# All eight column groups of the second modulation summed in the gates' stage

## The chip, the cores and the metric

The kernel runs on all 8 NeuronCores of one Trainium2 chip. Each core owns 64 of the 512 latent tokens and computes everything that those tokens need, so the cores don't talk to each other. The metric is the device time of the slowest core, in microseconds (us), and the median over several runs.

## The reference

One layer of a hybrid backbone: an adaLN modulation of the latent and the context tokens, one input projection, two groups of heads in parallel (a gated linear recurrence, and differential attention with rotary positions), an output projection, and a mixture of single-neuron experts. What matters here is the modulation. Its vector has six parts of 2048 columns, each a sum over the 2048 entries of SiLU(c):

```python
sh1, sc1, g1, sh2, sc2, g2 = jnp.split(c_act @ w_ada[l] + b_ada[l], 6, axis=-1)
h = rmsnorm(x, norm1_g[l]) * (1.0 + sc1) + sh1
parts = jnp.split(h @ w_in[l], IN_SPLITS, axis=-1)
...
x = x + g1 * (jnp.concatenate([hg_lat, da_lat], axis=-1) @ w_out[l])
x = x + g2 * peer(rmsnorm(x, norm2_g[l]) * (1.0 + sc2) + sh2, ...)
```

The first two parts (sh1, sc1) are needed at once, before the input projection. The other four, 8192 columns, are not read before the output projection, near the middle of the program. These four are called the second modulation here: a matrix of 2048 by 8192 in float32, 67 MB, that each core reads in full.

## The kernel before, in words

The program has five stages one after the other, each a block in which every engine has its own written-out list of instructions; a block ends when all engines have come to its end. The stages are the opening (first modulation, norm, `h`), the gates' stage (`gates_and_weights`), the keys' stage (`keys_and_weights`), the weighted sums, and the output with the experts.

**Units.** The input projection of the gates and the keys is cut into 24 units of 128 columns (one head each). A unit's weights come in one transfer of 1 MB (`load_unit`, line 81), ScalarE splits off a high part (`split_high`, line 88), VectorE the low part (`split_low`, line 96), and TensorE multiplies them with the tokens in four quarters (`quarter_of_unit`, line 102). A quarter is one step of the written-out order. The opening does two units, the gates' stage 16 (units 2 to 17, 64 steps), the keys' stage 6 (units 18 to 23, 24 steps). In the gates' stage two units make one head of the recurrence, so that a head takes eight steps: four quarters of a unit that also has the context tokens ("maj"), four of one that has not ("min").

**The gates' stage, step by step.** With `h, o = divmod(b, 8)` for step `b`: at `o == 0` ScalarE applies the sigmoid to the finished head (`take_min`), VectorE bounds it (`floors`), splits the next unit and, on even heads, collects the last pair's results; at `o == 1` VectorE scans (`scans`) and ScalarE makes exponentials; at `o == 4` VectorE splits a unit again and multiplies the query (`decayed_query`); at `o == 5` TensorE needs that query (`far`, line 812), and on odd heads VectorE prepares operands for `levels`, which TensorE runs at the end of `o == 7`. Beside this runs the light work: 48 transfers of 512 KB (`light`), one or two in each of the steps 0 to 43, each multiplied by TensorE at the end of its step (`light_unit`, line 787). Two buffers hold them.

**The second modulation.** Its 8192 columns are cut into eight groups of 1024, and a group into 16 transfers of 512 KB (128 entries of SiLU(c) by 1024 columns). VectorE multiplies each by its entries of SiLU(c) and adds it to an accumulator: one product. After 16 products it adds the bias; then TensorE sums the accumulator over the partitions in two halves, and ScalarE copies each half and stores it. The class `Wide` (line 134) holds the pattern: how many products there are in each step of a group, the last two entries (always 0) being the steps of the two sums. Two buffers hold the transfers, so that transfer `i` waits for product `i - 2`:

```python
if i >= len(st):
    sp.wait_ge(z["acc"], 17 * ((i - len(st)) // KT) + (i - len(st)) % KT + 1)
sp.dma_start(st[i % len(st)][:], dram["w_ada2"][self.first + j, kt]).then_inc(st_in[i % len(st)], 16)
```

The gates' stage has five of the eight groups, spread over twelve steps each (60 of its 64 steps); the keys' stage has three, over eight steps each (all of its 24).

**The queues.** All transfers from memory are issued by SyncE (SP), in the order in which they are written, and each wait there holds up what stands behind it. In the gates' stage SP's list for step `b` is: the light transfer of step `b + 1`, at `q == 1` the unit after next, then the modulation transfers of step `b + 1` (lines 519 to 525). On VectorE the products of a step stand at the end of that step's list (line 778), behind everything named above; in the keys' stage one product stands ahead of the softmax weights and the others behind them (lines 1037 to 1043).

**The keys' stage.** For each of eight keys: TensorE rotates it (`rotated`), VectorE and GpSimd combine it with sines and cosines (`sines`, line 981; line 923), one step later TensorE makes scores, VectorE takes maxima, ScalarE exponentials, VectorE the weights (`maxima`, `weights`), and a further step later TensorE turns the weighted block (`turned`).

Of the kernel before, what the change touches and what calls it, by code (L numbers as in the profile page):

```python
# [35 lines left out]
D = 2048  # L36
# [16 lines left out]
WIDE = 1024  # L53
# [398 lines left out]
LIGHT_STAGES = 2  # L452
LIGHTS_AT = [2] * 4 + [1] * (8 * (LIGHT_GROUPS - 1))
LIGHTS_AT += [0] * (GATE_STEPS - len(LIGHTS_AT))
WIDE_GATES = Wide(0, 5, (2, 2, 2, 2, 2, 2, 1, 1, 1, 1, 0, 0))


def lights_at(b):
    return range(sum(LIGHTS_AT[:b]), sum(LIGHTS_AT[:b + 1])) if b < GATE_STEPS else range(0)


FOLD_AT = {b + 1: l // 8 for b in range(GATE_STEPS) for l in lights_at(b) if l % 8 == 7}
TURNED = [event for b in range(GATE_STEPS) for event in [("fold", FOLD_AT.get(b))] * (b in FOLD_AT) + [("sum",) + s for s in WIDE_GATES.summed_at(b)]]


def gates_and_weights(nc, k, dram):

    with ExitStack() as ctx:  # L468
        sb = lambda n, s, d=F32: ctx.enter_context(nc.sbuf_tensor(n, s, d))
        sem = lambda n: k.semaphore(nc, n, passing=True)  # L470
        kz, wide = k.z, WIDE_GATES
        own, light = sb("h_own", [P, KT, OWN]), [sb(f"light{s}", [P, LIGHT]) for s in range(LIGHT_STAGES)]
# [379 lines left out]
KEY_STEPS = 4 * (HEAD_UNITS - GATE_UNITS)  # L852
KEYS = 4
ROTATED_AT = {2: 0, 4: 1, 6: 2, 9: 3, 13: 4, 17: 5, 21: 6, 24: 7}
WIDE_KEYS = Wide(WIDE_GATES.groups, 3, (3, 3, 3, 3, 2, 2, 0, 0))
assert WIDE_GATES.groups + WIDE_KEYS.groups == 4 * D // WIDE


def keys_and_weights(nc, k, dram):

    with ExitStack() as ctx:
        sb = lambda n, s, d=F32: ctx.enter_context(nc.sbuf_tensor(n, s, d))
        sem = lambda n: k.semaphore(nc, n, passing=True)
        kz, wide = k.z, WIDE_KEYS
        key = [k.keep] + [sb(f"da_key{s}", [P, TOK]) for s in range(1, KEYS)]
# [1017 lines left out]
```

## Time and profile before

| what | us |
|---|---|
| median of 3 runs | 1546.64 (1542.11 to 1564.18) |
| the profiled execution | 1539.7 |
| its span, slowest core (core 2) | 1538.2 |
| spans of the 8 cores | 1520.0 to 1538.2 |
| TensorE busy | 912.9 (59%) |
| VectorE busy | 760.7 (49%) |
| ScalarE busy | 296.2 |
| GpSimd busy | 401.9 |

The span runs from the first instruction to the last. A busy share is an average over five stages with different limits. The transfers moved 371.42 MB, in the mean 241 GB/s; the last third of the program is fetching expert rows at some 340 GB/s.

### The profile page before, as it was taken

What the parts mean: (1) busy time and instruction counts of PE and PEld (TensorE: products, weight loads), DVE (VectorE), ACT (ScalarE), POOL (GpSimd) and SP (SyncE); (2) the same over time, 40 slices, a digit from 0 to 9 for tenths busy, and PEclk for the clock granted to TensorE, in tenths of its full rate; (3) what the DMA queues carried; (4) which work ended last, traced back from release to release, by engine and by line L of the source; (5) the groups of instructions that cost most, each with busy time, mean ns of one, the idle gap of its engine ahead of it and who ended that gap; (6) DMA issues with size and microseconds to landing.
All of it is one profiled execution on the core that took longest, in us unless ns stands there. A gap on an engine that the chain in (4) does not pass through costs nothing. (4 is left out here: it accounts for less than half of the span.)

```text
span 1538.2 us, 13860 instructions; the slowest of 8 cores (1520.0 to 1538.2 us)
## 1 busy us (share of the span) xinstructions
PE 912.9 (59%) x4506; PEld 623.7 (41%) x4506; DVE 760.7 (49%) x935; ACT 296.2 (19%) x455; POOL 401.9 (26%) x317
## 2 busy tenths in 40 slices
PE   1597578888898968598774999998820000000005
PEld 0154445555656756467553788862310000000001
DVE  4432235464545653455451120002259988677786
ACT  4212323333323432121112222111100000000001
POOL 0112320212114102111000000000136768687650
PEclk9688689989998979788885989898865555555555
DMA  8997287575857360655452444669999999999994
GB/s 266 341 339 248 92 279 264 183 246 195 276 189 249 122 227 28 206 177 189 139 159 96 158 170 161 208 223 335 344 332 343 334 341 340 339 341 336 341 341 160
DMA packets 78775, 371.42 MB, mean 241 GB/s; under 512 B 9816, under 2 KB 16792, under 8 KB 50096
## 3 DMA queue, kind: packets, MB, share of 16 engines
q1 hardware_dynamic: 56784, 228.41, 44.2%
q0 software_dynamic: 18432, 134.23, 25.6%
q10 hardware_dynamic: 3488, 7.90, 1.3%
q8 instruction: 37, 0.61, 0.2%
q14 instruction: 34, 0.28, 0.1%
HBM read 360.51 MB, written 9.99 MB: 241 GB/s over the span
## 5 line engine op out<-in xcount | busy, mean ns | idle before, releaser
L1527 PE MATMUL p_rows<-x_own,twice_identity 64*64 64x512 f32 x8 | 7.8, 1080 | 354.6 <-DVE h L1659 354.6
L1407 POOL DMA_INDIRECT ring<-in_u,expert x64 | 116.0, 1812 | 353.2 <-PE p_rows L1478 286.7
L119 PE MATMUL p_unit<-h_hi,unit_high 128*128 128x512 f32 x384 | 176.5, 460 | 18.9 <-PEq L468 6.8
L1624 DVE SCALAR_TENSOR_TENSOR mod_scale<-ring,h 128x2048 f32<-128x2048 f32 x64 | 146.7, 2293 | 34.5 <-DMA ring<-in_u,expert 29.4
L120 PE MATMUL p_unit<-h_lo,unit_high 128*128 128x512 f32 x384 | 162.0, 422 | 0.0
L121 PE MATMUL p_unit<-h_hi,unit_low 128*128 128x512 f32 x384 | 160.9, 419 | 0.0
L1407 POOL DMA_INDIRECT ring<-in_v,expert x64 | 145.6, 2275 | 51.3 <-DVE mod_gate L1659 19.8
L176 DVE SCALAR_TENSOR_TENSOR mod_acc<-ada,c_act,mod_acc 128x1024 f32<-128x1024 f32 x75 | 100.7, 1343 | 105.7 <-DMA ada<-in_w_ada 103.4
L1527 PEld LDWEIGHTS p_rows<-x_own,twice_identity 64*64 64x64 f32 x8 | 1.1, 202 | 360.2 <-issue 360.2
L119 PEld LDWEIGHTS p_unit<-h_hi,unit_high 128*128 128x128 f32 x384 | 81.3, 212 | 85.5 <-issue 70.6
L99 DVE TENSOR_TENSOR unit_low<-unit_raw,unit_high 128x2048 fp32r<-128x2048 f32 x24 | 55.7, 2323 | 105.6 <-ACT unit_high L93 105.6
L1659 DVE SCALAR_TENSOR_TENSOR h<-ring,expert_weight,h 128x2048 f32<-128x2048 f32 x36 | 84.7, 2352 | 21.3 <-DMA ring<-in_v,expert 21.0
L120 PEld LDWEIGHTS p_unit<-h_lo,unit_high 128*128 128x128 f32 x384 | 80.9, 211 | 16.5 <-issue 2.0
L121 PEld LDWEIGHTS p_unit<-h_hi,unit_low 128*128 128x128 f32 x384 | 79.4, 207 | 19.0
L795 PE MATMUL p_m<-light,h_own 128*64 128x512 f32 x192 | 58.8, 693 | 45.6 <-DMA light<-in_w_light 45.4
L545 POOL TENSOR_SCALAR kept_head<-kept_head 128x704 f32<-128x704 f32 x8 | 7.0, 880 | 278.1 <-ACT decayed_maj L611 278.1
L127 PE MATMUL p_unit_context<-h_hi,unit_high 128*128 128x256 f32 x256 | 73.3, 286 | 3.4 <-ACT da_key L934 3.4
L128 PE MATMUL p_unit_context<-h_lo,unit_high 128*128 128x256 f32 x256 | 73.4, 287 | 0.0
L129 PE MATMUL p_unit_context<-h_hi,unit_low 128*128 128x256 f32 x256 | 73.4, 287 | 0.0
L1659 DVE SCALAR_TENSOR_TENSOR mod_gate<-ring,expert_weight,mod_gate 128x2048 f32<-128x2048 f32 x25 | 58.8, 2354 | 22.4 <-DMA ring<-in_v,expert 22.4
L257 POOL TENSOR_TENSOR squares<-h_hi,h_lo 128x768 f32<-128x768 f32 x16 | 30.2, 1886 | 151.5 <-PE p_scores L426 78.9
L1478 PE MATMUL p_rows<-ring,mix 128*64 128x512 f32 x256 | 63.7, 654 | 3.8 <-DMA ring<-in_w_out 2.3
(290 smaller groups left out, 1701.2 us busy)
## 6 DMA issues: line engine op xcount, KB each, us to landing
ada<-in_w_ada SPq DMA_DIRECT2D x80, 512.0 KB, 5.0
ada_stage<-in_w_ada SPq DMA_DIRECT2D x32, 1024.0 KB, 14.1
unit_raw<-in_w_head SPq DMA_DIRECT2D x24, 1024.0 KB, 8.2
light<-in_w_light SPq DMA_DIRECT2D x48, 512.0 KB, 6.5
value_weights<-in_w_iv SPq DMA_DIRECT2D x32, 512.0 KB, 4.7
ring<-in_w_out SPq DMA_DIRECT2D x16, 1024.0 KB, 7.2
ring<-in_w_query SPq DMA_DIRECT2D x16, 1024.0 KB, 30.8
ada_0b<-in_w_ada SPq DMA_DIRECT2D x24, 512.0 KB, 4.1
```

The source lines that it names most:

```text
L119: mm(dst, hi[:, w], tok(k.h_hi, kt), start=kt == 0, stop=False)
L120: mm(dst, hi[:, w], tok(k.h_lo, kt), start=False, stop=False)
L121: last = mm(dst, lo[:, w], tok(k.h_hi, kt), start=False, stop=kt == KT - 1)
L127: mm(ctx, hi[:, w], k.h_hi[:, kt, SEQ:TOK], start=kt == 0, stop=False)
L128: mm(ctx, hi[:, w], k.h_lo[:, kt, SEQ:TOK], start=False, stop=False)
L129: last = mm(ctx, lo[:, w], k.h_hi[:, kt, SEQ:TOK], start=False, stop=kt == KT - 1)
L176: v.scalar_tensor_tensor(acc[:], w[:], c, acc[:], ALU.mult, ALU.add).then_inc(z["acc"], 1)
L795: last = mm(M[side, :], own[:, kt], light[l % LIGHT_STAGES][:, t * 512:(t + 1) * 512], start=kt < 2, stop=kt >= KT - 2)
L1407: nc.gpsimd.indirect_dma_start(ring[row_place(n)][:], None, dram[table], bass.IndirectOffsetOnAxis(expert[:, pick:pick + 1], 0)).then_inc( ...
L1478: last = mm(A[side, cols(g)], whole[:, kt], ring[slot(n)][:, t * 512:(t + 1) * 512], start=kt < 2, stop=kt >= KT - 2)
L1624: v.scalar_tensor_tensor(products[:], ring[row_place(pick)][:], 1.0, h2[:], ALU.mult, ALU.mult, accum_out=pre[:, pick:pick + 1]).then_inc( ...
L1659: v.scalar_tensor_tensor(acc[:], row[:], w, acc[:], ALU.mult, ALU.add).then_inc(z["y"], 1)
```

## The change

The pattern of the gates' stage becomes the one that the keys' stage had (eight steps for a group), and it gets all eight groups, that is all 64 steps. The keys' stage gets none; its buffers for them stay allocated and unused.

```diff
-WIDE_GATES = Wide(0, 5, (2, 2, 2, 2, 2, 2, 1, 1, 1, 1, 0, 0))
+WIDE_GATES = Wide(0, 4 * D // WIDE, (3, 3, 3, 3, 2, 2, 0, 0))
...
-WIDE_KEYS = Wide(WIDE_GATES.groups, 3, (3, 3, 3, 3, 2, 2, 0, 0))
+WIDE_KEYS = Wide(WIDE_GATES.groups, 0, (3, 3, 3, 3, 2, 2, 0, 0))
```

With `D = 2048` and `WIDE = 1024`, `4 * D // WIDE` is 8. So 48 transfers of 512 KB (25.2 MB) with their products, three bias additions, six sums and six stores move from the keys' stage to the gates' stage; the total of work is the same. In the gates' stage a group now begins with each head and its last product stands in the head's step `o == 5`, its sums in `o == 6` and `o == 7`.

## Rows read from the trace of the kernel before

**Rows 1.** The page, its first line.
```profile
span 1538.2 us, 13860 instructions; the slowest of 8 cores (1520.0 to 1538.2 us)
```

**Rows 2.** Busy time by window: stretch, length, engines, clock, DMA share, GB/s.
```profile
191.00:613.00 422.00, 355.54 (x1730) 254.01 (x1731) 214.10 (x313) 138.36 (x202) 83.80 (x148) 0.90 0.61 206
620.00:831.00 211.00, 162.82 (x734) 123.97 (x734) 98.01 (x106) 31.73 (x50) 25.24 (x18) 0.84 0.48 157
...
620.00:689.00 69.00, 54.01 (x240) 41.59 (x240) 36.35 (x41) 10.40 (x15) 10.78 (x8) 0.83 0.62 207
```

**Rows 3.** The page's groups: busy, mean ns, idle before and its releaser.
```profile
L795 PE MATMUL p_m<-light,h_own 128*64 128x512 f32 x192 | 58.8, 693 | 45.6 <-DMA light<-in_w_light 45.4
```

**Rows 4.** TensorE's waits, gates' stage: total us, times, longest.
```profile
PE p_r L820 <- DVE query_decayed L725: 13.1, 2, 12.3
```

**Rows 5.** VectorE's waits, gates' stage.
```profile
DVE mod_acc L176 <- DMA ada<-in_w_ada: 103.4, 40, 7.8
```

**Rows 6.** TensorE's waits, keys' stage.
```profile
PE p_scores L1061 <- POOL rope_key L923: 26.5, 6, 11.4
PE p_t L1069 <- DVE weigh L1003: 10.4, 3, 3.9
```

**Rows 7.** Landing of line 163's transfers: gates' stage to 490 us, then keys' stage.
```profile
DMA to landing us min/median/max: 3.5/5.4/9.6
...
DMA to landing us min/median/max: 3.4/4.2/6.4
```

**Rows 8.** Timeline, gates' stage: start us, length, engine, line, idle before.
```profile
191.82 0.77 PE L119 MATMUL p_unit<-h_hi,unit_high 128*128 128x512 f32 x1 [6.40 <-PEq L201]
...
205.44 1.20 DVE L173 TENSOR_SCALAR mod_acc<-ada,c_act 128x1024 f32<-128x1024 f32 x1 [1.08 <-DMA ada<-in_w_ada]
...
361.01 1.02 PE L810 MATMUL p_t<-mod_acc,ones 128*1 128x512 f32 x2
...
371.99 0.75 DVE L173 TENSOR_SCALAR mod_acc<-ada,c_act 128x1024 f32<-128x1024 f32 x1
...
581.16 2.43 DVE L180 TENSOR_TENSOR mod_acc<-mod_acc,mod_bias 1x1024 f32<-1x1024 f32 x1 [0.17 <-DVE mod_acc L176]
...
591.34 1.02 PE L810 MATMUL p_t<-mod_acc,ones 128*1 128x512 f32 x2
```

**Rows 9.** Timeline, keys' stage: first product and bias of its groups one and three.
```profile
633.09 0.75 DVE L173 TENSOR_SCALAR mod_acc_b<-ada_0b,c_act 128x1024 f32<-128x1024 f32 x1 [0.17 <-DVE softmax_weights L1024]
...
680.07 1.21 DVE L180 TENSOR_TENSOR mod_acc_b<-mod_acc_b,mod_bias_b 1x1024 f32<-1x1024 f32 x1 [0.17 <-DVE mod_acc_b L176]
...
760.68 0.75 DVE L173 TENSOR_SCALAR mod_acc_b<-ada_0b,c_act 128x1024 f32<-128x1024 f32 x1
...
803.14 1.21 DVE L180 TENSOR_TENSOR mod_acc_b<-mod_acc_b,mod_bias_b 1x1024 f32<-1x1024 f32 x1 [0.53 <-DVE mod_acc_b L176]
```

**Rows 10.** Timeline, keys' stage: TensorE's steps and ScalarE's last copy.
```profile
620.07 0.77 PE L119 MATMUL p_unit<-h_hi,unit_high 128*128 128x512 f32 x1 [6.76 <-PEq L468]
...
686.77 1.02 PE L1061 MATMUL p_scores<-rope_key,query_blocks 128*128 128x512 f32 x2
...
688.15 1.02 PE L1075 MATMUL p_m<-mod_acc_b,ones 128*1 128x512 f32 x2
...
751.60 1.45 PE L1069 MATMUL p_t<-weigh,exp 128*128 128x64 f32 x12
...
753.92 0.50 PE L119 MATMUL p_unit<-h_hi,unit_high 128*128 128x512 f32 x1
...
758.21 0.40 PE L119 MATMUL p_unit<-h_hi,unit_high 128*128 128x512 f32 x1
...
762.85 0.79 PE L119 MATMUL p_unit<-h_hi,unit_high 128*128 128x512 f32 x1
...
812.50 1.45 PE L1069 MATMUL p_t<-weigh,exp 128*128 128x64 f32 x12
...
831.40 0.49 ACT L949 ACTIVATE attention_weights<-p_t 128x384 f32<-128x384 f32 x1 [3.89 <-PE p_t L1069]
```

## The prediction

> **What bounds the kernel now.** I read the span first, then cut it into stages by window, then asked in the two stages that the change touches who waits for whom, and last followed single stretches in the timeline. The profiled execution took 1539.7 us, 1.5 beyond its span of 1538.2 [rows 1] and 7 below the median of 1546.6; I work out a difference against the profiled execution and add it to the median. The gates' stage is 422 us long and the keys' stage 211; neither has an engine that is always busy: VectorE works 214 of 422 us and 98 of 211, and the transfers fill 0.61 and 0.48 of the DMA engines [rows 2]. So both are chains of waits. In the gates' stage TensorE idles 45.6 us for light transfers [rows 3] and 13.1 for the decayed query [rows 4], while VectorE idles 103.4 us, 40 times, for the modulation's own transfers [rows 5]. The reader should see here that VectorE's idle time is no free room for products: most of it is the product stream waiting for itself, because only two buffers are in flight. In the keys' stage TensorE waits 26.5 us for rotated keys and 10.4 for softmax weights [rows 6], both of which stand behind products in VectorE's list.
>
> **What the change removes (keys' stage).** All products and sums leave, and what is left is TensorE's own work if each attention chain fits into a step. A bare step is 758.21 - 753.92 = 4.3 us, 24 of them 103. A head adds its scores (686.77 to 688.15, 1.4), its turning (1.45) and its rotation (762.85 - 758.21 less a bare step, 0.35), 3.2, eight times 26 [rows 10]. The opening matmul takes 0.77 us where a running one takes 0.40, so a first quarter at the lower clock level costs some 3 us more. From 812.50 to the end of the last copy (831.40 + 0.49) are 19.4 us; without two turnings and a head's other matmuls (counted above) and without one sum and its copy (1.6) 13 stay. Together 145, which is 66 less than 211. The other bound counts only the named waits and the six sums at 1.0 us: 26.5 + 10.4 + 6 = 43 [rows 6, 10]. I take 60, nearer to the upper one, because the granted clock in this stage was 0.84 of full speed against 0.90 in the gates' [rows 2], and a step after a wait runs at the lower level, so that a wait removed gives back more than its length. **Term: -60.** The stores, the key loads and the unit loads come no later than before, since SP's list there only gets shorter; next late in this stage is the last key's chain at its end, which stays.
>
> **What it adds (gates' stage).** A group now starts with each head and ends in it, and the head can't end before its group: sum 0 stands in TensorE's step 6, sum 1 in step 7, and the next head's sigmoid waits for that step. So a head becomes one serial loop of three parts.
>
> First, from the end of sum 1 to the next first product: 361.01 + 1.02 to 371.99, 10.0 us [rows 8], filled by the store's copy, the sigmoid, the bounds and a split, all ahead of the products in VectorE's list.
>
> Second, the product phase, first product to end of the bias. The same pattern ran three times in the keys' stage, the second time between the other two: 633.09 to 681.28, 48.2 us, and 760.68 to 804.35, 43.7 [rows 9]. What sets it is the two buffers: two products per landing and product, a landing being 4.2 us in the median there. In the gates' stage up to 490 us, where light transfers share SP's list, it was 5.4 [rows 7]. Two of the 16 transfers are already in, seven pairs remain, so the dearer landing gives 7 x 1.2 = 8.4 on top of the mean 46, that is 54.4. On the other side the new head moves 24 transfers of 512 KB and two of 1 MB, 14.7 MB, in some 71 us, 207 GB/s, just the rate of the first keys' group [rows 2], which took 48.2. I take 51 for the heads with light work and 46 for the two without. VectorE's own work inside the phase (scans, a split) I cost at nothing beyond it: the keys' groups carried maxima, sines and a split in the same place; if that cover is thinner, 4 us a head are added.
>
> Third, from the end of the bias to the end of sum 1: 583.59 to 592.36, 8.8 us [rows 8], with TensorE at the lower clock after its wait, as it will be in each head now; a light unit's matmuls add 58.8 / 48 = 1.2 [rows 3].
>
> So a head with light work takes 10.0 + 51 + 10.0 = 71, and one without 10.0 + 46 + 8.8 = 65. The first head has 205.44 - 191.82 = 13.6 in place of 10.0 [rows 8]. Sum: 74.6 + 5 x 71 + 2 x 65 = 560 against 422. **Term: +138.** Queued behind the waiting transfers is the light transfer of the next step, since SP waits for each third transfer until a product of its own step is done; TensorE then waits for the light transfers in the early steps and for the query in step 5, whose VectorE instruction now stands behind twelve products. These waits lie inside the product phase and add nothing to it, but they are the first to show. The unit loads stand three steps ahead of their split, at 9 us a step far enough.
>
> The rule of the Trainium skill that speaks here is in "DMA: Bandwidth & Descriptors", section "Anatomy of one DMA": a transfer costs some 2.0 us and its bytes at 436 GB/s, 3.2 us for 512 KB as an estimate from that page. By it the phase would be seven times 1 us shorter than in the keys' stage, 39 us, and the whole change about -10 us. The trace disagrees, since its median landings are 4.2 and 5.4, and even its shortest 3.4 [rows 7].
>
> **The sum.** -60 + 138 = +78 us: 1539.7 becomes 1618 and the median of 1546.6 becomes **1624 us**. With every unknown at its cheap end (phase 43.7 throughout, a third part of two sums and one bare step at full clock, 6.3, keys -66) heads take 61 and 60, the first 65, and the gates' stage 490: +2 us, 1549. With the dear ends (phase 54.4 and 4 more, 48.2 without lights and 4 more, keys -43) they take 78 and 71, the first 82: 614, and +149 us, 1696.
>
> **The rivals.** (a) *VectorE's idle time takes the products in, and it gets faster.* If TensorE still led in every head, the heads would keep their 52 us, six more sums would add 6, and the time would be 1546.6 - 60 + 6 = 1493. It decides in step 5: the twelfth product must be done before TensorE reaches `far`, at most 33 us into the head (six steps of 4.3 with a light unit's 1.2). For it: VectorE is half idle [rows 2], and `far` waited for its query only twice [rows 4]. Against it: twelve products at 46/16 = 2.9 us, behind an opening of 10.0, end after 45 us. Page "Perfetto Trace Analysis" of the Trainium skill, section "Optimization Strategy", would favour this case, since it counsels to interleave regimes whose most-contended engine differs. The trace bears it out little, because here no engine is contended and the wait is a loop. Chance 6%.
>
> (b) *Only bytes count.* If the stream stretched the stage just by the added 25.2 MB at the 340 GB/s that the last third of the program reaches, the gates would grow by 74 us, and the time would be 1546.6 + 74 - 60 = 1561, within 2%. For it: transfers fill only 0.61 of the DMA engines. Against it: a latency loop doesn't run at full rate, as the keys' groups show (207 GB/s at best). With the cheap ends above this makes 14%.
>
> (c) *Lights and products hold each other up.* With the phases at their dear ends and the keys' stage giving 60, the heads take 78 and 71, and the time is 1546.6 + 192 - 60 = 1679. For it: TensorE lost 45.6 us to light transfers already [rows 3], and SP's wait will stand ahead of each. Against it: the light transfer is wanted a step later and sum 0 waits for the group anyway. Chance 12%.
>
> That the change doesn't do what it says is excluded: the pattern's 64 steps are just the stage's, and all eight groups have a place.
>
> **How the numbers follow.** 68% for the loop of 71 us (1580 to 1660), 12% for (c), 14% for (b) and the cheap ends, 6% for (a). The range runs from 1570 to 1672: below it lie (a) and half of (b), above it half of (c), about 2 in 10. Two per cent, about what a measurement of this kernel tells from no change, is 31 us: faster than 1516 has 6%, within 1516 to 1578 13%, slower 81%.
>
> **What would show it.** In the changed profile the gates' stage should be some 560 us with heads of about 70, sum 0 (L810) waiting for the bias (L180) in nearly every head, `far` (L820) waiting for the query in nearly every head with 5 to 20 us each, and light waits (L795) well over 45.6 us. VectorE's wait for the modulation's transfers should be 165 us or more (103.4 for 80 products, now 128). The keys' stage should be 145 to 155 us with no wait for rotated keys beyond the last head's. I am wrong if the heads stay under 60, which would mean that the landing shortened to its minimum or that the phase overlaps the head's opening; or if the keys' stage keeps waits that had other causes than products.

## The result and the profile after

The changed kernel takes **1630.61 us** (median of 4 runs, 1617.12 to 1637.03). Four runs of the kernel before gave 1545.74 (1542.11 to 1564.18). The ratio is **1.0546, 95% interval 1.0452 to 1.0640**: slower by 5.5%, some 85 us, where 78 were forecast. In some runs of the kernel before and of the variants below the cores of one die run some per cent longer at a lower granted clock; these runs are left out of all ratios and, from here on, of the medians. The profiled execution of after has a span of 1634.0 us on core 7, 96 above that of before [rows 1].

The page after, its first line and two groups (columns as in [rows 3]):

```profile
span 1634.0 us, 13865 instructions; the slowest of 8 cores (1602.2 to 1634.0 us)
...
L176 DVE SCALAR_TENSOR_TENSOR mod_acc<-ada,c_act,mod_acc 128x1024 f32<-128x1024 f32 x120 | 166.7, 1389 | 169.6 <-DMA ada<-in_w_ada 166.7
...
L795 PE MATMUL p_m<-light,h_own 128*64 128x512 f32 x192 | 71.3, 830 | 115.5 <-DMA light<-in_w_light 115.5
```

TensorE's idle time for light transfers rose from 45.4 [rows 3] to 115.5 us, and VectorE's for the modulation's transfers from 103.4 [rows 5] to 166.7. Neither engine got more instructions over the whole program, and in the gates' stage both became idler, VectorE by little. The next view is busy time by window on core 7, the gates' stage and then the keys' stage to just short of its end (columns as in [rows 2]):

```profile
191.00:768.00 577.00, 406.07 (x1740) 279.53 (x1739) 280.98 (x366) 139.85 (x206) 82.52 (x148) 0.79 0.58 194
771.00:931.00 160.00, 151.17 (x710) 124.75 (x710) 32.82 (x55) 28.36 (x44) 24.18 (x18) 0.78 0.16 50
```

The gates' stage went from 422 to 577 us. VectorE does 281 us of work in it against 214 [rows 2], still just half the time. TensorE's 406 us against 355.5 go with a lower granted clock, 0.79 against 0.90; no run holds the clock fixed, so what it adds to a head isn't told apart. The DMA engines' share fell from 0.61 to 0.58 although 25.2 MB more go through: they are not the limit. From the first matmul of the gates' stage to the first of the keys' stage the eight cores took 420 to 434 us before and 569 to 583 after, 150 more in the mean. From its first matmul to the end of ScalarE's last copy the keys' stage lasts 146 us on core 5, 160 on core 2 and 163 on core 7, where it was 206 to 213. On core 2, the slowest before, +149 and -52 make 97, where its spans are 93 apart; the medians of the timed runs are 85 apart.

How the loop of a head looks is best seen in VectorE's timeline of core 7 in head 2 of the eight, counted from 0, with TensorE's two sums ahead and behind (start, length, instruction, idle time before it):

```profile
345.53 1.21 PE L810 MATMUL p_t<-mod_acc,ones 128*1 128x512 f32 x2
...
351.98 0.53 DVE L691 TENSOR_SCALAR kept_head<-kept_head 128x64 f32<-128x64 f32 x2 [15.76 <-ACT kept_head L599]
...
354.48 2.29 DVE L99 TENSOR_TENSOR unit_low<-unit_raw,unit_high 128x2048 fp32r<-128x2048 f32 x1 [1.14 <-ACT unit_high L93]
...
359.34 0.90 DVE L749 TENSOR_REDUCE recurrence_weights<-masked 64x64 f32<-64x448 f32 x1 [0.17 <-DVE masked L746]
360.17 0.73 DVE L173 TENSOR_SCALAR mod_acc<-ada,c_act 128x1024 f32<-128x1024 f32 x1
...
382.31 2.67 DVE L176 SCALAR_TENSOR_TENSOR mod_acc<-ada,c_act,mod_acc 128x1024 f32<-128x1024 f32 x2 [5.51 <-DMA ada<-in_w_ada]
387.84 1.28 DVE L176 SCALAR_TENSOR_TENSOR mod_acc<-ada,c_act,mod_acc 128x1024 f32<-128x1024 f32 x1 [2.86 <-DMA ada<-in_w_ada]
...
410.93 1.21 DVE L180 TENSOR_TENSOR mod_acc<-mod_acc,mod_bias 1x1024 f32<-1x1024 f32 x1 [0.17 <-DVE mod_acc L176]
...
417.31 1.02 PE L810 MATMUL p_t<-mod_acc,ones 128*1 128x512 f32 x2
```

The three parts of the forecast lie one behind the other: from the end of sum 1 to the first product 13.4 us (bounds, split, the last pair's results), from there to the end of the bias 52.0 (each product waits for its transfer), and to the end of the next sum 1 another 6.2. The first row of VectorE shows the other half of the loop: for 15.8 us it had nothing to do, because the head's sigmoid waits for TensorE's last step, which stands behind sum 0, and stands behind the copy of sum 1 in ScalarE's own list. Over the stage this wait is the second largest of VectorE; its waits on core 7 (total us, times, longest):

```profile
DVE mod_acc L176 <- DMA ada<-in_w_ada: 166.7, 76, 6.3
DVE kept_head L691 <- ACT kept_head L599: 87.9, 7, 15.8
```

The second came 7 times in eight heads. In the profile of before it came 3 times, but there VectorE waited for ScalarE's split of a unit instead, a wait that is 8.0 us in after; the same view of before, gates' stage, core 2:

```profile
DVE unit_low L99 <- ACT unit_high L93: 64.5, 11, 18.2
DVE kept_head L691 <- ACT kept_head L599: 26.0, 3, 15.0
```

So VectorE waits behind ScalarE for about as long as before (90.5 and 95.9 us together). What is new is the place: the wait now stands at the end of a head, behind its products, and is part of the circle.

### The profile page after: what moved, and what is told of

It reads as the page before. It is cut to its first block and busy times, and to the rows that moved or that the text cites. A ratio compares the mean times of both kernels' runs of the same rounds, so it can differ in the third digit from the quotient of the medians.

```text
span 1634.0 us, 13865 instructions; the slowest of 8 cores (1602.2 to 1634.0 us)
## 1 busy us (share of the span) xinstructions
PE 944.6 (58%) x4506; PEld 644.8 (39%) x4506; DVE 760.0 (47%) x935; ACT 296.8 (18%) x455; POOL 396.6 (24%) x317
## 5 line engine op out<-in xcount | busy, mean ns | idle before, releaser
L176 DVE SCALAR_TENSOR_TENSOR mod_acc<-ada,c_act,mod_acc 128x1024 f32<-128x1024 f32 x120 | 166.7, 1389 | 169.6 <-DMA ada<-in_w_ada 166.7
L119 PE MATMUL p_unit<-h_hi,unit_high 128*128 128x512 f32 x384 | 187.8, 489 | 18.2 <-PEq L201 6.4
L120 PE MATMUL p_unit<-h_lo,unit_high 128*128 128x512 f32 x384 | 171.5, 447 | 0.0
L121 PE MATMUL p_unit<-h_hi,unit_low 128*128 128x512 f32 x384 | 168.3, 438 | 0.0
L1407 POOL DMA_INDIRECT ring<-in_v,expert x64 | 137.8, 2153 | 57.1 <-DVE mod_gate L1659 17.6
L795 PE MATMUL p_m<-light,h_own 128*64 128x512 f32 x192 | 71.3, 830 | 115.5 <-DMA light<-in_w_light 115.5
L119 PEld LDWEIGHTS p_unit<-h_hi,unit_high 128*128 128x128 f32 x384 | 87.2, 227 | 89.5 <-issue 73.3
L120 PEld LDWEIGHTS p_unit<-h_lo,unit_high 128*128 128x128 f32 x384 | 87.3, 227 | 17.6 <-issue 2.3
L121 PEld LDWEIGHTS p_unit<-h_hi,unit_low 128*128 128x128 f32 x384 | 86.0, 224 | 20.7
L795 PEld LDWEIGHTS p_m<-light,h_own 128*64 128x64 f32 x192 | 12.7, 162 | 132.0 <-issue 131.3
```

What stands on the lines that cost most here:

```text
L119: mm(dst, hi[:, w], tok(k.h_hi, kt), start=kt == 0, stop=False)
L120: mm(dst, hi[:, w], tok(k.h_lo, kt), start=False, stop=False)
L121: last = mm(dst, lo[:, w], tok(k.h_hi, kt), start=False, stop=kt == KT - 1)
L176: v.scalar_tensor_tensor(acc[:], w[:], c, acc[:], ALU.mult, ALU.add).then_inc(z["acc"], 1)
L795: last = mm(M[side, :], own[:, kt], light[l % LIGHT_STAGES][:, t * 512:(t + 1) * 512], start=kt < 2, stop=kt >= KT - 2)
L1407: nc.gpsimd.indirect_dma_start(ring[row_place(n)][:], None, dram[table], bass.IndirectOffsetOnAxis(expert[:, pick:pick + 1], 0)).then_inc( ...
```

## The experiments

**The loop** says that a head is a serial circle of opening, products and tail, and that the two buffers set the middle part. **Rival 1** says that it is the bytes that were added, or VectorE that is full. **Rival 2** says that light transfers and products hold each other up in SP's list. The ratio of each run is against the kernel before, timed on the same chip; differences in us are against its median there, and those against after may compare different chips.

**The pattern alone** (`e1_pattern_alone`): the kernel before, with the dense pattern in the gates' stage but its five groups, the keys' stage untouched. No byte changes its stage.

```diff
-WIDE_GATES = Wide(0, 5, (2, 2, 2, 2, 2, 2, 1, 1, 1, 1, 0, 0))
+WIDE_GATES = Wide(0, 5, (3, 3, 3, 3, 2, 2, 0, 0))
```

> The kernel before with the dense pattern (3, 3, 3, 3, 2, 2, 0, 0) for its five groups of the gates' stage; three groups stay in the keys' stage, so no transfer, product or sum changes its stage. Theory (each head with a group is a serial loop of opening, product phase at two buffers' landing time, and tail): the first five heads take 70 to 84 us as in the changed kernel (some 375 together), the other three run at TensorE's pace, some 46 each: 513 against 422, so about +88 us, 1634. Rival 'bytes': the stage moves the same bytes as before, so no change, 1546. Rival 'VectorE is full': the same number of products, so no change, 1546.

Measured: 1603.70 us against 1547.07, ratio 1.0364 (1.0305 to 1.0422), some 57 us slower. The gates' stage takes 480 to 501 us on the eight cores, before 420 to 434, with no product more. On core 7 VectorE works 217 us in it (214 in [rows 2]), and the transfers fill 0.53 of the DMA engines where they filled 0.61; below that line stand TensorE's waits there:

```profile
192.00:672.00 480.00, 370.21 (x1732) 259.07 (x1732) 217.17 (x315) 138.10 (x202) 78.39 (x148) 0.87 0.53 182
...
PE p_m L795 <- DMA light<-in_w_light: 102.4, 28, 9.4
PE p_r L820 <- DVE query_decayed L725: 1.6, 2, 0.9
```

Most of the light waits of after are there already. Neither bytes nor VectorE's load can do that, so rival 1 falls. My size was off (88 expected): five heads with a group take 367 us on core 7, near the 359 of the forecast, but the three without last only 31 to 44 us, not 46; TensorE has no wait left there but 1.6 us for the query.

**The keys' stage emptied** (`e4_keys_empty`): the kernel before without the keys' groups (three of eight groups of the second modulation are left out; a small copy fills their place in the result).

```diff
-WIDE_KEYS = Wide(WIDE_GATES.groups, 3, (3, 3, 3, 3, 2, 2, 0, 0))
+WIDE_KEYS = Wide(WIDE_GATES.groups, 0, (3, 3, 3, 3, 2, 2, 0, 0))
...
+            sp.dma_start(dram["mod2"][:, 5 * WIDE:], dram["b_ada2"][:, 5 * WIDE:])
```

> The kernel before with its gates' stage untouched and no modulation in the keys' stage; three of the eight groups are left out (a small copy fills their place). This is the change's gain alone. Theory: the keys' stage falls from 211 us to what the changed kernel shows, 142 to 160 depending on the core's granted clock: 1546 - 54 = 1492 (1480 to 1500). Rival 'the keys' stage gained only because the stage before it was stretched': less than 40 us.

Measured: 1482.91 us, ratio 0.9589 (0.9551 to 0.9626), 64 us gained (the forecast's term was -60). Busy time of core 7, the gates' and the keys' stage:

```profile
194.00:630.00 436.00, 354.92 (x1732) 254.40 (x1732) 214.59 (x315) 138.38 (x202) 83.23 (x148) 0.91 0.61 200
631.00:777.00 146.00, 136.25 (x722) 111.79 (x722) 32.85 (x55) 28.30 (x45) 24.36 (x18) 0.93 0.17 55
```

The gates' stage is what it was (421 to 436 us on the eight cores), so the whole gain is the keys' stage, which takes 144 to 146 us on all eight. With this and the pattern alone the 85 us split: +57 for packing five groups into a head each, -64 for the keys, and, by difference, +92 for the three groups that fill the last three heads (on core 7 from 31 to 44 us each up to 66 to 72).

**A third buffer** (`e2_three_buffers`): the changed kernel with three buffers of 512 KB in the gates' stage, so that a transfer waits for the product three before it. Room comes from the bias row, which moves into a free half of another tile.

```diff
-st, ... = [sb(f"ada2_{s}", [P, WIDE]) for s in range(2)], ...
+st, ... = [sb(f"ada2_{s}", [P, WIDE]) for s in range(3)], ...
```

> The changed kernel with a third buffer of 512 KB for the modulation's transfers in the gates' stage (the bias row moves to a partition of the masks' tile to make room; nothing else differs). Theory of the two-buffer loop: three products per landing (5.3 to 6 us) and product (1.4) in place of two, the product phase falls from 53 to some 40 us, heads from 73 to 58 (51 without light work), the gates' stage from 577 to some 460: 1515 us (1500 to 1545). Rival 'bytes': bytes are the same, 1630. Rival 'VectorE is full': its work is the same, 1630. Rival 'lights queue behind the waiting transfers': half of the light waits (115.5 us) may go, some 1570.

Measured: 1544.82 us, ratio 0.9987 (0.9958 to 1.0017), no difference from the kernel before: **86 us come back, as much as the change had cost.** The gates' stage still takes 485 to 502 us, some 67 more than in before; the keys' stage's gain makes up for the rest. My 1515 was too low: it took phases of 40 us, and heads 1 to 5 have 43.6 in the mean on core 5. The shortest product phase of a head with light work on core 5, first product and bias in the timeline:

```profile
341.08 0.73 DVE L175 TENSOR_SCALAR mod_acc<-ada,c_act 128x1024 f32<-128x1024 f32 x1
...
380.39 1.22 DVE L182 TENSOR_TENSOR mod_acc<-mod_acc,level_masks 1x1024 f32<-1x1024 f32 x1 [0.17 <-DVE mod_acc L178]
```

The landing of its modulation transfers from 200 to 600 us, core 5:

```profile
DMA to landing us min/median/max: 3.5/5.7/10.3
```

The phase is 40.5 us where head 2 of after has 52; in the mean of heads 1 to 5 core 5 has 43.6 here and 52.6 in after. The landing did not get shorter (its median in after is 5.0); three transfers are on their way instead of two, and VectorE's wait for them on that core is

```profile
DVE mod_acc L178 <- DMA ada<-in_w_ada: 73.8, 38, 6.2
```

against 166.7 us, 76 times, on core 7 of after. The Trainium skill's "Perfetto Trace Analysis", section "Optimization Strategy", says that the same gap, repeating on the engine that should be saturated, can mean that there isn't room enough for the next tile, and names the buffer count. By these rows the trace agrees for VectorE in the product phase.

To see whether a third buffer helps any kernel as much, it was given to the kernel before:

> The kernel before (five groups over twelve steps in the gates' stage, three in the keys') with a third buffer in the gates' stage alone. Theory: the same loop makes part of the light and query waits there (58.7 us), the heads fall from 52 to 47, the gates' stage by some 35 us: 1512. Rival 'bytes' or 'VectorE is full': no change, 1547.

`e7_before_three`, the same edit on the kernel before, gives 1519.95 us against 1541.84, ratio 0.9889 (0.9832 to 0.9946): 17 us by the ratio, 22 by the medians. That is 3 to 4 us for each of its five groups, where the eight of the changed kernel gained 11 each. So most of the 86 is not a general gain but hangs on what the change did: where twelve steps share 16 products, a third buffer is worth far less.

**Half a product** (`e3_half_product`): the changed kernel with products, bias and sums over 512 of 1024 columns, the transfers whole (half of the second modulation's columns are left out).

```diff
-v.scalar_tensor_tensor(acc[:], w[:], c, acc[:], ALU.mult, ALU.add)...
+v.scalar_tensor_tensor(acc[:, 0:512], w[:, 0:512], c, acc[:, 0:512], ALU.mult, ALU.add)...
...
```

> The changed kernel in which each product (and bias addition) covers 512 of the 1024 columns only, with all transfers whole; half of the second modulation is left out. A product falls from 1.39 to some 0.75 us. Theory of the loop: one product stands in each cycle of two, so 7 x 0.65 + 1.9 for the two prefetched and the bias is 6 us a head, 50 us in all: 1580. Rival 'VectorE is full': 128 x 0.65 = 83 us and the rest of its chain: 1547 or less. Rival 'bytes': no change, 1630.

Measured: 1599.78 us, ratio 1.0347 (1.0288 to 1.0406), 31 us less than after. A product went from 1.28 to 0.75 us. VectorE's wait on core 7, and the landing there from 200 to 600 us, became:

```profile
DVE mod_acc L176 <- DMA ada<-in_w_ada: 208.7, 92, 7.3
...
DMA to landing us min/median/max: 3.5/5.2/10.3
```

Of some 68 us of VectorE's time that were saved (128 products at 0.53), 42 turned into waiting for transfers (208.7 against 166.7), and the phases got 4 us a head shorter, not 6. That is near what the loop says: of two products one runs beside the other's landing, so 7 x 0.53 count, and with the two prefetched products and the bias (0.53 each) 5.3 us. The landing's median rose from 5.0 to 5.2 us, which by an estimate (7 x 0.2) takes 1.4 of that back. My 1580 was too low because I took 0.65 for a product's saving and the landing as a constant.

**Lights in a queue of their own** (`e6_lights_apart`): the changed kernel, but the light transfers are issued by ScalarE at the end of its list for a step, so that they don't stand behind SP's waits.

```diff
-            sp.dma_start(light[l % LIGHT_STAGES][:], ...)
+            act.dma_start(light[l % LIGHT_STAGES][:], ...)
```

> The changed kernel with the light transfers issued by ScalarE at the end of its step list in place of SP, so that they no longer stand behind SP's waits for products. Theory of the loop: TensorE's light waits (115 us) only show where TensorE runs ahead of a head whose length the product phase sets; they fall below 60 us, waits for the query and for the sums take their place, and the time stays within 20 us of 1630. Rival 'lights behind the waiting transfers hold TensorE and with it the loop': the light waits go and the time with them, 1550 to 1575.

Measured: 1620.15 us, ratio 1.0556 (1.0487 to 1.0626); after has 1.0546. Nothing gained. TensorE's waits in the gates' stage, core 4:

```profile
PE p_r L821 <- DVE query_decayed L726: 122.1, 8, 27.1
PE p_m L796 <- DMA light<-in_w_light: 41.0, 13, 6.3
PE p_t L811 <- DVE mod_acc L180: 13.3, 7, 3.3
```

The light waits are 41.0 us here (115.5 on core 7 of after), `far` waits for its query in 8 of 8 heads, 122.1 us instead of 44.0, and the phases are as long as in after (53.1 us in the mean of heads 1 to 5). The wait changed its name and place, and the time did not follow. That refutes rival 2 and shows that the 115.5 us of the page were a symptom.

**The opening moved** (`e11_products_first`): the changed kernel with the first three products ahead of the bounds and the split in VectorE's list.

```diff
+ahead = list(wide.at(b)) if o == 0 else []
+for i in ahead:
+    wide.product(nc, dve, k, z, st, s_a, acc, bias, z["bias_in"], i)
 if o == 0:
     floors(h)
...
-for i in wide.at(b):
+for i in wide.at(b) if not ahead else []:
```

> The changed kernel with the three products of a head's first step moved ahead of the bounds and the split in VectorE's list. Theory of the loop in series: the first product starts right behind sum 1, so the opening part (9 to 14 us a head in the changed kernel) nearly vanishes, while the bounds, the split and the collection now stand inside the product phase (53 us), which grows by a few us as far as landings don't hide them: 7 to 8 us less a head, 55 to 60 us in all, some 1570. Rival 'the opening lies beside the product phase, whose length the landings alone set': under 15 us.

Measured: 1603.17 us, ratio 1.0395 (1.0344 to 1.0447): 23 us gained of the 55 to 60 expected, between both theories and nearer to the rival's 15. One head on core 7, sum 1, first product and bias:

```profile
351.00 1.02 PE L813 MATMUL p_t<-mod_acc,ones 128*1 128x512 f32 x2
352.12 0.75 DVE L173 TENSOR_SCALAR mod_acc<-ada,c_act 128x1024 f32<-128x1024 f32 x1 [8.15 <-PE p_t L813]
...
414.79 1.21 DVE L180 TENSOR_TENSOR mod_acc<-mod_acc,mod_bias 1x1024 f32<-1x1024 f32 x1 [0.17 <-DVE mod_acc L176]
```

The opening is gone (0.1 us), but the phase takes 63.9 us here; in the mean of heads 1 to 5 it grew from 53.1 to 60.9, and the opening that it took in had been 11.1. VectorE no longer waits for the sigmoid (it waits 8.15 us for the sums, ahead of the phase), but the bounds, the split and the collection still have to be done by the same engine, now between its products. So some 8 of the 11 us come back inside the phase. My theory had the landings hide most of that work and the rival had them alone set the phase's length; neither is so.

**Towards a better kernel.** With the price known, the third buffer was given to both stages of the kernel before (5 and 3 groups); then also lights on ScalarE; then, with lights on SP again, the first products ahead of the bounds; last, on top of these, with six groups of ten steps in the gates' stage and two of twelve steps in the keys' stage:

```diff
-WIDE_GATES = Wide(0, 5, (2, 2, 2, 2, 2, 2, 1, 1, 1, 1, 0, 0))
+WIDE_GATES = Wide(0, 6, (2, 2, 2, 2, 2, 2, 2, 2, 0, 0))
...
-WIDE_KEYS = Wide(WIDE_GATES.groups, 3, (3, 3, 3, 3, 2, 2, 0, 0))
+WIDE_KEYS = Wide(WIDE_GATES.groups, 2, (2, 2, 2, 2, 2, 2, 1, 1, 1, 1, 0, 0))
```

> The kernel before with a third buffer in the gates' stage and in the keys' stage. Theory: the keys' product phase falls from 46 to some 36 us a group, the keys' stage from 211 to 180, on top of the run with three buffers in the gates' stage alone: 1482. Rival 'the keys' waits come from the order on VectorE, not from landing': no more than 10 us below that run.

> The kernel before with three buffers in both stages and the light transfers issued by ScalarE. Theory of the loop: where the products no longer set a head's length, the light waits that are left (some 30 us) are real, and taking SP's waits from ahead of them gives 10 to 20 us below the run with three buffers in both stages: 1465. Rival: the wait moves to ScalarE, whose list now stops for TensorE's use of a light buffer, and the time rises by up to 20 us.

> The kernel before with three buffers in both stages and, in the gates' stage, the products of a head's first step ahead of the bounds and the split. With twelve-step groups only some heads have products there, and TensorE leads in most: 5 to 20 us below the run with three buffers in both stages, 1475.

> The same with six groups of ten steps (2, 2, 2, 2, 2, 2, 2, 2, 0, 0) in the gates' stage and two of twelve steps in the keys' stage: a third of the change's move, with a sparser pattern. Theory: a group costs the keys' stage 7 to 13 us with three buffers and the gates' stage about as much, so within 10 us of the run with five and three groups, 1475.

| kernel | us | ratio to before | 95% interval |
|---|---|---|---|
| three buffers in both stages (e8) | 1489.73 | 0.9680 | 0.9634 to 0.9725 |
| e8, and lights on ScalarE (e10) | 1495.25 | 0.9703 | 0.9656 to 0.9751 |
| e8, and products first (e12) | 1485.26 | 0.9624 | 0.9589 to 0.9658 |
| e12 with 6 and 2 groups (e13) | 1478.94 | 0.9585 | 0.9546 to 0.9625 |

The third buffer alone brings 52 us. Lights on ScalarE again bring nothing, where 10 to 20 us were expected. The others came out 4 to 10 us above what was expected. Products first and the new split go in the right direction, but e8 and e12, and e12 and e13, overlap in their intervals; e13 against e8 does not. **e13 beats both kernels**: 63 us under before. That a sixth group is better placed in the gates' stage is not shown; with a third transfer on its way and ten steps to a group it costs nothing that these runs could see.

## Why the prediction was right, and where its steps were off

**Keys, -60: right.** 64 us by the emptied stage, 49 and 52 on cores 7 and 2 in the profile of after. Of TensorE's waits [rows 6] only the last head's are left on core 7 (2.6 us for its rotated key, 3.4 for its weights), as forecast; the whole view from 760 to 936 us reads:

```profile
PE p_unit L119 <- PEq L468: 6.1, 1, 6.1
PE p_t L1069 <- DVE weigh L1003: 3.4, 1, 3.4
PE p_scores L1061 <- POOL rope_key L923: 2.6, 1, 2.6
PE p_r L1055 <- ACTq L937: 2.4, 1, 2.4
```

The 146 us of core 5, and the 144 to 146 of the emptied stage, answer the 145 of the forecast. That cores 2 and 7 take 160 and 163, above the 145 to 155 that were to show it, goes with a lower granted clock, told in the last section.

**Gates, +138: the right mechanism, some 10% small.** 577 us came where 560 were forecast; the mean of the eight cores is +150. Part by part on core 7 (worked out from timelines like that of head 2 above; light work in heads 0 to 5):

| part | forecast | heads 1 to 5, mean | heads 6 and 7, mean |
|---|---|---|---|
| sum 1 to first product | 10.0 | 11.1 | 11.7 |
| first product to bias | 51 (46 without lights) | 53.1 | 48.3 |
| bias to end of sum 1 | 10.0 (8.8) | 7.3 | 6.7 |

The sums, 71.5 against 71 and 66.7 against 65, agree better than the parts; that is luck, since a part that was too short and one that was too long cancel. *The opening* alternates: 8.7 to 10.8 us on odd heads and some 13.5 on even ones, where VectorE also collects the last pair's results (L746 to L749 in the timeline). The forecast took one head's value [rows 8] for all; two rows, one of each parity, were needed. *The phase* is 2 us longer than the 51 that were taken, and shorter than the 54.4 that the dearer landing alone had given, so the two parts of that guess aren't told apart. But VectorE's own work inside the phase, which was put at nothing, does cost: where the opening moved into it, the phase grew by 8 us. *The tail* is shorter by 2 to 3 us. The forecast took a tail in which TensorE had waited for the bias and came out of it at the lower clock level; in the profile of before that sum reads:

```profile
583.85 1.86 PE L810 MATMUL p_t<-mod_acc,ones 128*1 128x512 f32 x2 [5.06 <-DVE mod_acc L180]
```

In head 2 of after TensorE came just in time, and its first sum ran at the full clock (1.02 us for two matmuls, 1.00 granted from 412 to 418 us):

```profile
412.41 1.02 PE L810 MATMUL p_t<-mod_acc,ones 128*1 128x512 f32 x2 [0.20 <-DVE mod_acc L180]
```

```profile
412.00:418.00 6.00, 5.80 (x22) 2.57 (x20) 0.15 (x1) 0.59 (x1) 0.00 (x0) 1.00 0.91 306
```

*The first head* was the largest miss, 84.2 us against 74.6 on core 7 (75 to 84 on the eight cores): its phase took 58.2, seven more than the 51 of a head with lights, and its opening 16.7, three more. It has twelve light transfers where the others have eight, which the forecast didn't count; that this is the cause isn't shown.

**Which waits show it: half wrong.** VectorE's wait for transfers (165 or more; 166.7 came) and light waits "well over 45.6" (115.5) were right. `far` waiting in nearly every head, and sum 0 waiting for the bias in nearly every head, were not; TensorE's waits in the gates' stage of after, core 7:

```profile
PE p_m L795 <- DMA light<-in_w_light: 115.5, 31, 9.1
PE p_r L820 <- DVE query_decayed L725: 44.0, 3, 28.1
...
PE p_t L810 <- DVE mod_acc L180: 3.7, 3, 2.0
```

`far` waited three times, up to 28.1 us, and these were heads 5, 6 and 7, where the light work ends or is over. In the other heads TensorE had lost the time earlier, at lights that stood behind the product stream in SP's list, and came late to `far` and to the sums. The step that failed is the one that put light waits and the later ones into the same head: they are in series on one engine, so the first to come takes the time and the next find little left. With the lights moved out of the way, `far` waited in 8 of 8 heads and sum 0 in 7, as the prediction had written for the kernel as it was. The sum did not depend on it, because it was made on the loop and not on the waits.

**The rivals.** (a), VectorE takes it in, 1493, (b), only bytes count, 1561, and (c), lights and products hold each other up, 1679, all lie outside the runs (1617 to 1637); (b) also falls by the pattern alone, where no byte moved. (c) also fell by lights in a queue of their own. The third buffer names the piece of the loop that matters. The rule that the prediction held against the trace, in the Trainium skill's "DMA: Bandwidth & Descriptors", section "Anatomy of one DMA", would have made -10 us, since 512 KB would land in an estimated 3.2 us by that page. The section gives its figures for transfers that GpSimd issues, and these are SP's, so it is no rule for them and the runs don't speak against it. The trace of after has other figures, as that of before did, with a median of 5.0 us from 200 to 600 us and 3.4 at the least:

```profile
DMA to landing us min/median/max: 3.4/5.0/10.0
```

## What to carry to other kernels

Idle time of an engine is room only if the work that is put there does not wait for itself: sum the loop (here opening, transfers over buffers, tail) and compare it with the time the step has now, and do it before the bytes are counted. The wait with the largest number need not be the cause; take it away for one run, and if the total stays and another wait takes the time, look for the loop behind both. Where a stream of transfers sets a phase, try another buffer for it first: here it gave 52 us, and a better split of the work only a few more.

## What the runs showed of the hardware

In the profile of after, cores 2, 3, 6 and 7 ran the keys' stage at a granted clock of 0.81, a value between the two levels (1.2 and 2.4 GHz are 0.5 and 1.0), and the others at 1.00. Core 7, then core 5, in a stretch of that stage:

```profile
790.00:890.00 100.00, 100.00 (x484) 83.97 (x483) 21.55 (x32) 18.71 (x28) 14.13 (x11) 0.81 0.12 42
```

```profile
790.00:870.00 80.00, 79.86 (x451) 67.42 (x450) 17.30 (x27) 16.54 (x26) 11.66 (x9) 1.00 0.12 40
```

TensorE was busy all the time on both, with 484 matmuls in 100 us on one and 451 in 80 us on the other; on those four cores the keys' stage is some 15 us longer (160 to 163 us against 145 to 146). It belongs to that execution and not to the change: with lights in a queue of their own and with half a product, whose keys' stage has the same instructions, all eight cores had 1.00 there. It may be a part of why the two profiled spans are 96 us apart and the timed medians 85; no run shows it. No cause told above rests on it. What chooses such cores stays open; no run here tells it apart.

The landing of 512 KB was not a constant of the stage. Its median was 5.0 us with two buffers in after, 5.2 with products of half the length and 5.7 with three buffers, while the shortest stayed at 3.4 to 3.5. So a faster loop lost a little of its gain to the landing.
